# Attention probabilities turned by a product with a diagonal matrix

## The edit

A tile `share` of 128 x 8 x 128 is added. In place of scaling the exponentials, VectorE multiplies the identity by each head's reciprocal sums, which makes a diagonal matrix per head. In place of a transpose with the identity, TensorE multiplies: with the tile of exponentials as the stationary operand and the diagonal as the moving one, the product is the transposed tile with its columns scaled.

```diff
+        share = sb("share", [P, NH, P])
...
                             for c in range(3):
-                                last = pe.transpose(banks[4 + s][:, c * P:(c + 1) * P],
-                                                    lg[:, i, c * P:(c + 1) * P], ident[:])
+                                last = pe.matmul(banks[4 + s][:, c * P:(c + 1) * P],
+                                                 lg[:, i, c * P:(c + 1) * P], share[:, i, :],
+                                                 start=True, stop=True)
                             last.then_inc(turnd, 1)
...
                         for i in range(4 * q, 4 * q + 4):
-                            dve.tensor_scalar(lg[:, i, :], lg[:, i, :], st[:, 0, i:i + 1], None, ALU.mult
+                            dve.tensor_scalar(share[:, i, :], ident[:], st[:, 0, i:i + 1], None, ALU.mult
                                               ).then_inc(probs, 1)
```

## What the kernel has to compute

```python
logits = einsum(qb, kw) * (HEAD_DIM ** -0.5)          # 128 queries x 384 keys
logits = where(valid, logits, -1e30)
m = maximum(max(logits, -1), sink_l)
e = exp(logits - m)
probs = e / (sum(e, -1) + exp(sink_l - m))
out = einsum(probs, vw)
```

## The kernel as it stood

| | |
|---|---|
| median of 3 runs | 4150.04 us (4149.8 to 4161.46) |
| profiled execution, its own time | 4160.59 us |
| span of its trace | 4158.7 us |
| mean granted TensorE clock, whole span | 0.954 |
| TensorE matmul busy | 3400.7 us, 82% |
| VectorE busy | 2564.3 us, 62% |
| ScalarE busy | 1272.6 us, 31% |
| first and last transpose of the attention blocks | 331.3 and 498.5 us |
| granted clock from 340 to 465 us, in steps of 25 us | 0.80, 0.80, 0.80, 0.78, 0.77 |

### Profiler output for the unedited kernel

How to read it: one execution, slowest core, us unless ns; L and a number is a source line. 1 busy time by engine, 2 the same in 40 slices (tenths; PEclk the granted TensorE clock), 3 DMA queues, 4 the chain that set the end, 5 groups by cost and what they waited for, 6 DMA issues and landing times.

```text
span 4158.7 us, 47442 instructions
## 1 busy us (share of the span) xinstructions
PE 3400.7 (82%) x12308; PEld 1886.0 (45%) x12308; DVE 2564.3 (62%) x5492; ACT 1272.6 (31%) x3626; POOL 1367.9 (33%) x1239
## 2 busy tenths in 40 slices
PE   9996676899998878978878878887887887887776
PEld 4434423888898344433333334333433333433222
DVE  2315485566664588866667676766676766676444
ACT  0004463333332233323333333333333333333222
POOL 0000001000000034435545544553554554554554
PEclk9987788999998989999999999999999999999999
DMA  2110146112210579989999999998999999999998
GB/s 81 40 47 10 37 153 214 48 42 53 53 48 16 232 314 399 417 355 421 421 368 422 421 416 371 422 421 365 421 422 368 422 421 367 421 421 393 422 421 337
DMA packets 282839, 1189.97 MB, mean 286 GB/s; under 512 B 89888, under 2 KB 135456, under 8 KB 150304
## 3 DMA queue, kind: packets, MB, share of 16 engines
q0 software_dynamic: 147456, 1073.81, 62.5%
q1 hardware_dynamic: 133152, 114.98, 8.6%
q10 hardware_dynamic: 2176, 0.52, 0.1%
HBM read 1154.09 MB, written 35.13 MB: 286 GB/s over the span
## 4 chain that ended last, share of the span: by engine, by line
DVE 22%; DMA 17%; PE 13%; issue 10%; ACT 2%; POOL 2%; DVEq 1%; ACTq 0%; POOLq 0%; SPq 0%
DMA mixT<-in_uv,ex_picks 12%; PE ps L1552 8%; DVE ex_more L1813 6%; DMA ex_more<-in_uv,ex_picks 5%; DVE mixT L1813 4%; PE ps L1504 3%; POOL mixT L1405 1%; DVE ex_hot L1788 1%; DVE ex_hot L1791 1%; DVE ex_row L1793 1%; PE ps L1484 1%; DVE ex_sc L1751 1%; DVE ex_i L1757 1%; DVE ex_at L1757 1%; DMA ex_ahead<-hidden 1%
## 5 line engine op out<-in xcount | busy, mean ns | idle before, releaser
L1552 PE MATMUL ps<-mixT,ex_diag 128*128 128x512 f32 x2048 | 944.7, 604 | 218.0 <-ACT ex_diag L1651 217.8
L1552 PE MATMUL ps<-ex_more,ex_diag 128*128 128x512 f32 x2048 | 938.1, 601 | 210.1 <-ACT ex_diag L1651 210.1
L1405 POOL DMA_INDIRECT mixT<-in_uv,ex_picks x512 | 637.5, 1245 | 824.8 <-PE ps L1552 700.9
L1813 DVE CUSTOM_DVE_ANT_0 mixT<-mixT,ex_hc 128x1024 f32<-128x1024 f32 x512 | 616.5, 1224 | 380.7 <-DMA mixT<-in_uv,ex_picks 353.0
L1813 DVE CUSTOM_DVE_ANT_0 ex_more<-ex_more,ex_hc 128x1024 f32<-128x1024 f32 x512 | 616.1, 1224 | 318.7 <-DMA ex_more<-in_uv,ex_picks 295.6
L1405 POOL DMA_INDIRECT ex_more<-in_uv,ex_picks x512 | 613.2, 1198 | 571.0 <-PE ps L1552 422.2
L1552 PEld LDWEIGHTS ps<-mixT,ex_diag 128*128 128x128 f32 x2048 | 377.1, 191 | 723.3 <-issue 374.5
L1552 PEld LDWEIGHTS ps<-ex_more,ex_diag 128*128 128x128 f32 x2048 | 368.5, 190 | 689.9 <-issue 368.0
L1643 ACT ACTIVATE ex_act_z<-ex_z 128x2 f32<-128x2 f32 x512 | 104.1, 203 | 1419.9 <-DVE ex_z L1813 1419.7
L1651 ACT ACTIVATE ex_diag<-ident,ex_wt 128x128 f32<-128x128 f32 x1024 | 346.9, 386 | 0.0
L196 PE MATMUL ps<-xT,pr_w 128*128 128x512 f32 x640 | 277.9, 597 | 6.7 <-DMA xT<-in_x_t 6.7
(11 more groups left out here) (291 smaller groups left out, 3616.9 us busy)
## 6 DMA issues: line engine op xcount, KB each, us to landing
chunks<-pc_st SPq DMA_DIRECT2D x16, 1280.0 KB, 8.0
rc_dia<-chunks SPq DMA_DIRECT2D x248, 64.0 KB, 2.4
rc_stk<-chunks SPq DMA_DIRECT2D x32, 384.0 KB, 4.2
pr_w<-in_w_tiles SPq DMA_DIRECT2D x20, 512.0 KB, 3.3
feat<-in_wq SPq DMA_DIRECT2D x8, 1024.0 KB, 12.6
mixT<-in_uv,ex_picks POOLq DMA_INDIRECT x512, 11.4
ex_more<-in_uv,ex_picks POOLq DMA_INDIRECT x512, 12.1
xT<-in_x_t SPq DMA_DIRECT2D x16, 256.0 KB, 5.8
```

The source lines that it names most:

```text
L1405: pool.indirect_dma_start(out=slot[j], out_offset=None, in_=uv, in_offset=bass.IndirectOffsetOnAxis(ap=picks[b][:, j:j + 1], axis=0),).the ...
L1552: last = pe.matmul(ps[:, m * HALF:(m + 1) * HALF], diag[:, j, :], slot[j][:, D + m * HALF:D + (m + 1) * HALF], start=False, stop=False)
L1813: dve.tensor_tensor_reduce(slot[j][:, 0:D], slot[j][:, 0:D], hc[:], 1.0, 0.0, ALU.mult, ALU.add, z[:, j:j + 1]).then_inc(dotted, 1)
```

## A guess before measuring

TensorE's loop over pairs of heads was taken to limit each block's second half. Losses of 3.1 us less 0.6 given back leave 2.6 a block; 8 x 2.6 = 21, 4150 + 21 = 4171 us, between 4162 and 4182.

## On the chip

Change in run time: +0.25%.

The changed kernel took 4167.72 us (median of 15 runs, 4159.22 to 4173.11). The kernel before, run beside it, took 4156.41 us (15 runs, 4149.8 to 4161.46). The ratio is 1.0025, with a 95% interval of 1.0017 to 1.0033: slower by 10.4 us, between 7 and 14 (the two medians are 11.3 us apart). The profiled execution has a span of 4167.1 us.

A forecast was written before the change was run, and what follows sets the result against it.

The forecast's parts named there:

- VectorE's saving is worth nearly nothing: Scaling ahead of the turning: 128x128 instead of 128x384 per head, about 0.2 us less each, some 13 us in all, mostly lost.
- The first pair loses about 0.5 us, the last two 0.67 each: Each block's loop over pairs: turning grows 0.67 us at full clock; the first pair loses about 0.5 after slack behind exponentials.
- The second pair loses 1.3 us, and the clock gives back 0.6 if it rises at the same moment: Second pair's turning, at half clock, grows 1.3 us; V products pushed behind the clock's rise give back some 0.6 a block.
- the plain price of the second records: Each pair's turning: six tiles, each with a second record, 6 x 0.11 = 0.67 us more at the full clock.
- The rival of the prediction: First two pairs at full clock return about 3 us a block, near 4147 us; chances: within 0.3% 0.12, faster 0.03.

## Looking back

### Why the prediction was right in its direction and its range, and off by half in its size

The forecast was 4171 us, 21 us above the 4150 us of the first three runs. Measured were 4167.72 us beside 4156.41 for the kernel before, ratio 1.0025 (1.0017 to 1.0033). The time lies in the stated range of 4162 to 4182, but part of the nearness is the base, which was 6 us higher over fifteen runs. The change itself cost 10.4 us, half of what was forecast.

**The main cause.** "Turning" a tile here means making its transpose, in either way. A transpose of a 128x128 float32 tile is one record of TensorE, a float32 product two. The attention has 192 such tiles, six for each pair of heads, in eight blocks of four pairs, in a loop where TensorE sets the pace: of a pair's 2.30 to 2.37 us at the full clock it waited 0.32 to 0.39 for the copies before; in the changed kernel it waited 0.4 us in all ahead of its products with V. At the full clock six tiles take 0.87 us transposed and 1.60 us as products, and a whole pair (turning, copies by ScalarE, products with V, from the start of its turning to the next) takes 2.30 to 2.37 us before and 2.97 in the changed kernel. With TensorE's part alone, products with the identity and the scaling as before, the kernel took 1.0020 of the time before (1.0011 to 1.0029), a block 23.85 us against 22.54. With every transpose issued twice and no product the ratio was 1.0028 (1.0017 to 1.0039), a block 23.95. The changed kernel's block is 24.00, 1.46 us longer than before, 11.7 us over the eight.

**VectorE's saving is worth nearly nothing: right.** Its four scalings ahead of the first pair fell from 1.41 to 0.88 us. The first pair is turned 0.14 us earlier in its block, and ScalarE, still at its exponentials, starts its copies no sooner. With VectorE's part alone (it writes the diagonal tiles, and TensorE transposes as before) the ratio was 1.0003 (0.9994 to 1.0012). The 13 us of VectorE time that the forecast saw saved were too many: one operation fell by 0.13 us (416 to 283 ns), and VectorE is busy for 8.1 us less in the whole trace.

**The first pair loses about 0.5 us, the last two 0.67 each: right.** Measured 0.49 us (the step to the second pair grew from 4.28 to 4.91 us, less the 0.14 earlier start), 0.61 and 0.60. At the half clock the first pair's six added records took 1.39 us (2.93 against 1.54), where the forecast estimated 1.3.

**The second pair loses 1.3 us, and the clock gives back 0.6 if it rises at the same moment: this step failed.** In each block TensorE's granted clock falls to 0.50, the half clock, and comes back to 1.00 after the first turning. The second pair was priced at the half clock, as in the block that the forecast was read from, where the clock rose 8.6 us after the first turning. That block had the latest rise of six (5.3 to 8.6 us, 7.1 in the mean) and the longest step from the second pair to the third (3.58 us, against 2.74 to 3.53 in the others). In the same block of the changed kernel the clock rose 4.7 us after the first turning, ahead of the second pair (4.9 in the mean of six blocks), so that this pair is turned at the full clock in 1.60 us, against 1.54 for half the records at the half clock. In the mean of six blocks the step from the second pair to the third fell from 3.26 us to 2.99. A gain of 0.27 us stands where a loss of 0.7 was put: 0.97 us a block, 7.8 us over eight, most of the difference between 21 and 11.7.

The earlier return comes with TensorE's added work. Over six blocks the clock came back 4.1 to 4.4 us after the first turning with TensorE's part alone and 5.0 to 5.4 with every transpose doubled, but 5.4 to 8.7 with VectorE's part alone, about as in the kernel before (5.3 to 8.6).

The clock's share was tested on the kernel before. With products that nobody reads put into TensorE's idle time of 6.2 us ahead of the first turning, 5.4 us in each block, the granted clock stayed at 1.00 in nearly every block (from 324.1 us to the last turning it was at 0.50 once, for 3.4 us) and the kernel took 0.9967 of its time (0.9955 to 0.9980), the first two pairs 0.78 us less each. With 10.6 us of such products in both kernels, the full clock from 325 us on and ScalarE's exponentials out of the way, the change cost 2.44 us a block, 19.5 us. Four pairs at the forecast's 0.67 us would be 2.68 us, so the plain price of the second records was sized to within a tenth. The change as it was costs 1.46 us a block: on balance the earlier return of the clock and the slack behind the exponentials hide about 1 us of the 2.44. How the two share the first pair, these runs don't say.

The rival of the prediction, that a busier TensorE gets its clock back sooner, was right in its direction (4.9 us after the first turning in the mean against 7.1) and wrong in its reach: it was put at 3 us a block for the first two pairs. Only the second pair was reached. The first is turned at the half clock in both kernels (1.54 us before, 2.93 changed), and its products with V run at it too, but for their last moments in the changed kernel's later blocks (2.02 us before, 2.05 to 2.18 changed).

The transposes ran at both clocks: six took 0.87 us at a granted clock of 1.00 and 1.54 at 0.50. Doubling the transposes alone brought the clock back 5.0 to 5.4 us after the first turning, against 5.3 to 8.6 before. Products with V stand beside the transposes in every block, so no run here shows what transposes do without them.

### What to carry to other kernels

Fusing the scaling into the transposes took 0.13 us off each of VectorE's operations (416 to 283 ns), and VectorE was not on the path; no run here has a scaling that is. In float32 it doubled TensorE's records for those tiles, 224 ns a tile against 110, and TensorE was the engine that set the pace (0.3 to 0.4 us of waiting for the copies in a pair's 2.3 before). Work taken from an engine that then waits for another is worth what the next wait leaves of it: here 0.14 us of a shorter operation vanished behind ScalarE's exponentials. And where a stage runs in part at the half clock, added TensorE work has to be priced at both clocks, over several blocks and not one, and with the moment of the rise left open. Idle TensorE time ahead of a chain that waits for it can be worth filling, as 5.4 us of unread products a block made the kernel before 14 us faster; 10.6 us a block held up the first turning and made it 10 us slower.

### What the runs showed of the hardware

The granted clock of the attention blocks read 0.50 or 1.00 in each stretch of 1 us, but for those in which it changed. The traces give it as such a share alone, and no run shows a frequency.

In the five kernels without filler it stood at 0.50 in each of the eight blocks, in one stretch that began before the first turning and ended after it, of 10.24 or 6.83 us. In time of the trace, from fall to rise:

| | block 1 | block 2 | block 3 | blocks 4 to 8 | rise after the 1st turning, blocks 2 to 7 |
|---|---|---|---|---|---|
| before | 326.82 to 337.06, 10.24 | 350.71 to 360.95, 10.24 | 371.19 to 381.43, 10.24 | 10.24 each | 5.3 to 8.6 |
| VectorE's part alone | 328.37 to 338.61, 10.24 | 348.85 to 359.09, 10.24 | 372.75 to 382.99, 10.24 | 10.24 each | 5.4 to 8.7 |
| every transpose twice | 326.36 to 336.60, 10.24 | 350.26 to 360.50, 10.24 | 377.56 to 384.39, 6.83 | 6.83 each | 5.0 to 5.4 |
| changed | 326.14 to 336.38, 10.24 | 353.45 to 360.28, 6.83 | 377.34 to 384.17, 6.83 | 6.83 each | 4.7 to 5.3 |
| TensorE's part alone | 327.47 to 334.30, 6.83 | 351.37 to 358.19, 6.83 | 375.26 to 382.09, 6.83 | 6.83 each | 4.1 to 4.4 |

The first block's logits have some time at 0.50 besides: 3.4 us in the kernel before (320.0 to 323.4), in the changed one and with the transposes doubled, and with one part alone the end of a stretch that was under way when they began (to 324.1 and 325.0 us).

The kernel before shows that the moment drifts against the block: the clock fell 20.5 or 23.9 us after its last fall, while the blocks took 21.96 to 23.15 us, and the second step lies between 2.74 and 3.58 us.

Unread TensorE work can shorten a kernel: 128 added records of 0.33 us each, 43 us of TensorE time, took 14 us off the total.

A float32 product of two 128x128 tiles takes 224 ns at the full clock, a transpose 110: in a later stage of the kernel before, at a granted clock of 1.00, eight products in a row took 1.79 us from the first start to the next instruction's (1018.13 to 1019.92 us), and eight transposes 0.87 (1017.26 to 1018.13). The trace shows a product as two records and a transpose as one, each of about 110 ns. The expectations also say pass for such a record: the traces show the records alone, and no run here shows a pass apart from them.
